# x in two loads of 1 MB and the first two weight slabs as one pair

## The diff under test

x is loaded as two pairs of tiles, 1 MB each, with rows of 8 KB, and the first two slabs as one pair like the later ones. The order is x 0 and 1, slabs 0 and 1, x 2 and 3, slabs 2 and 3. Seven issues become four. Whoever waited for a tile or a single slab now waits for its pair. The host lays x out to match.

```diff
--- before.py
+++ after.py
@@ -188,9 +188,8 @@
         ps = [ctx.enter_context(nc.psum_tensor(f"bank{b}", [P, C], F32)) for b in range(8)]
 
         s_slab = [sem(f"slabs_landed{n}") for n in range(RING // GROUP)]
-        s_first = [sem(f"first_slab{n}_landed") for n in range(GROUP)]
         s_last = [sem(f"last_slab{n}_landed") for n in range(GROUP - 1)]
-        s_x = [sem(f"x_tile{j}_landed") for j in range(NT)]
+        s_x = [sem(f"x_tiles{2 * j}_{2 * j + 1}_landed") for j in range(NT // 2)]
         s_pa, s_pb, s_pr, s_pk = (sem(f"{n}_landed") for n in ("parameters_a", "parameters_b", "rows", "key_angles"))
         s_id, s_iota = sem("identity_made"), sem("numbers_made")
         s_spread, s_gains = sem("rows_spread"), sem("rows_spread_copied")
@@ -235,9 +234,6 @@
 
         @block.sync
         def _(sp):
-            def first_load(s):
-                sp.dma_start(raw[:, s, :], one_slab(s)).then_inc(s_first[s], 16)
-
             def group_load(s):
                 if s >= RING:
                     sp.wait_ge(s_used, s - RING + GROUP)
@@ -245,14 +241,11 @@
                              slabs[s // GROUP].rearrange("p (a n) -> p a n", a=GROUP)).then_inc(s_slab[s % RING // GROUP], 16)
 
             def x_load(j):
-                sp.dma_start(x_tok[:, j, :], x_all[j]).then_inc(s_x[j], 16)
+                sp.dma_start(x_tok[:, 2 * j:2 * j + 2, :], x_all[j].rearrange("p (t n) -> p t n", t=2)).then_inc(s_x[j], 16)
 
             x_load(0)
-            first_load(0)
+            group_load(0)
             x_load(1)
-            first_load(1)
-            x_load(2)
-            x_load(3)
             group_load(2)
             sp.dma_start(pb[:, :], par_b).then_inc(s_pb, 16)
             for s in range(4, SLABS - GROUP, GROUP):
@@ -283,12 +276,10 @@
         def _(pe):
             def landed(s):
 
-                if s < GROUP:
-                    pe.wait_ge(s_first[s], 16)
-                elif s >= SLABS - GROUP:
+                if s >= SLABS - GROUP:
                     pe.wait_ge(s_last[s - SLABS + GROUP], 16)
                 else:
-                    pe.wait_ge(s_slab[s % RING // GROUP], 16 * (s // RING + (s % RING >= GROUP)))
+                    pe.wait_ge(s_slab[s % RING // GROUP], 16 * (s // RING + 1))
 
             def own_slab(s, bank, lhs, first, last):
 
@@ -309,7 +300,7 @@
 
 
             def turn_x(t):
-                pe.wait_ge(s_x[t], 16)
+                pe.wait_ge(s_x[t // 2], 16)
                 for b in range(2):
                     if t >= 2:
                         pe.wait_ge(s_xg, 2 * (t - 2) + b + 1)
@@ -609,7 +600,7 @@
 
 
             for t in range(NT):
-                act.wait_ge(s_x[t], 16)
+                act.wait_ge(s_x[t // 2], 16)
                 if t >= 2:
                     act.wait_ge(s_sq, t - 1)
                 act.activation(sq[:, t % 2, :], x_tok[:, t, :], ACT.Square, accum_out=x_ss[:, t:t + 1]).then_inc(s_sq, 1)
@@ -1175,7 +1166,7 @@
             *(columns(a[n][0])[:, K_ORDER] for n in ("mlp_norm", "ple_norm")), off,
             blocks(p[mine]).reshape(P, -1), *tables], axis=1)
         in_maps.append({f"in_{k}": np.ascontiguousarray(v, dtype=np.float32) for k, v in {
-            "slabs": slabs.reshape(-1, GROUP, P, SLAB).transpose(0, 2, 1, 3).reshape(-1, P, GROUP * SLAB), "x_all": x[token_order(c)].reshape(NT, P, D),
+            "slabs": slabs.reshape(-1, GROUP, P, SLAB).transpose(0, 2, 1, 3).reshape(-1, P, GROUP * SLAB), "x_all": x[token_order(c)].reshape(NT // 2, 2, P, D).transpose(0, 2, 1, 3).reshape(NT // 2, P, 2 * D),
             "par_a": par_a, "par_b": par_b, "par_r": np.concatenate([par_r, *by_row], axis=1),
             "par_k": np.concatenate(keys, axis=1)}.items()})
     nc = bass.Bass("TRN2", target_bir_lowering=False, dynamic_dma_scratch_size=1024)
```

## The computation

```python
h = rms_norm(x, mix_norm)                 # x: 512 x 1024
proj = h @ w_in                           # attention q, k, v, retention q, k, v, gates
...                                       # attention, retention, gates, w_out
x = x + jnp.square(jax.nn.relu(hm @ w_up)) @ w_down
gate = jax.nn.sigmoid(rms_norm(x, ple_norm) @ w_ple_gate)
x = x + gate * (p_i @ w_ple)
```

## Baseline

| what | value |
|---|---|
| time before, median of 3 runs | 226.21 us (223.86 to 228.63) |
| the profiled execution: its time | 228.12 us |
| its span, slowest core | 226.6 us (cores 222.5 to 226.6) |
| TensorE busy, matmul | 196.4 us (87%) |
| VectorE, ScalarE busy | 65.4 us (29%), 37.7 us (17%) |
| read from HBM by a core | 69.40 MB |
| TensorE's waits for slabs at L297, both groups | 12.7 us |
| first tile of x landed | 5.8 us |
| last slab landed | 215.48 us |

### One profiled run, no edit

The page is one execution under the profiler, slowest core; times in us unless marked ns, Lnnn a source line. Parts: engine busy times, 40 slices in busy tenths (PEclk is TensorE's granted clock), DMA queues, the critical chain, the costliest instruction groups (busy, mean ns, idle before and its releaser), DMA issues.

```text
span 226.6 us, 3029 instructions; the slowest of 8 cores (222.5 to 226.6 us)
## 1 busy us (share of the span) xinstructions
PE 196.4 (87%) x1052; PEld 103.4 (46%) x1052; DVE 65.4 (29%) x211; ACT 37.7 (17%) x75; POOL 0.9 (0%) x8
## 2 busy tenths in 40 slices
PE   7399999999999999999996979999997667656880
PEld 7276963444546746877722333333332122111570
DVE  0220668887888230202071220000000000000453
ACT  0444009131027511000101010210020011000141
POOL 1000000000000000000000000000000000000000
PEclk9769999999999999999999999999999999999997
DMA  5899999999999999999999999999999999999701
GB/s 117 185 354 310 330 343 343 314 356 321 344 336 333 349 324 331 336 327 315 347 333 350 320 331 343 333 333 343 338 336 321 340 344 341 346 311 348 248 16 46
DMA packets 10866, 69.85 MB, mean 308 GB/s; under 512 B 1346, under 2 KB 1762, under 8 KB 2916
## 3 DMA queue, kind: packets, MB, share of 16 engines
q1 hardware_dynamic: 10512, 69.50, 92.2%
q10 hardware_dynamic: 340, 0.17, 0.3%
HBM read 69.40 MB, written 0.26 MB: 307 GB/s over the span
## 4 chain that ended last, share of the span: by engine, by line
PE 59%; DMA 32%; SPq 2%; DVE 2%; issue 2%; ACT 1%; DVEq 0%; ACTq 0%
DMA raw_slabs<-in_slabs 32%; PE bank L297 21%; PE bank L364 12%; PE bank L326 7%; PE bank L463 6%; PE bank L302 3%; SPq L244 2%; PE bank L586 2%; PE bank L431 2%; PE bank L485 2%; PE bank L373 2%; PE bank L407 1%; PE bank L450 1%; PE bank L340 0%; DVE x_gained L1034 0%
## 5 line engine op out<-in xcount | busy, mean ns | idle before, releaser
L297 PE MATMUL bank<-raw_slabs,x_gained 128*64 128x512 f32 x256 | 57.9, 596 | 4.3 <-DMA raw_slabs<-in_slabs 3.8
L297 PE MATMUL bank<-raw_slabs,x_all 128*64 128x512 f32 x128 | 30.0, 598 | 9.0 <-DMA raw_slabs<-in_slabs 8.9
L297 PEld LDWEIGHTS bank<-raw_slabs,x_gained 128*64 128x64 f32 x256 | 18.3, 137 | 37.4 <-issue 36.9
L364 PE MATMUL bank<-x_gained,raw_slabs 128*128 128x512 f32 x64 | 28.3, 595 | 0.0
L297 PEld LDWEIGHTS bank<-raw_slabs,x_all 128*64 128x64 f32 x128 | 9.0, 136 | 27.6 <-issue 27.6
L1065 DVE SCALAR_TENSOR_TENSOR x_gained<-bank,small,x_own 128x256 f32<-128x256 f32 x2 | 0.9, 480 | 69.7 <-PE bank L297 69.7
L326 PE MATMUL bank<-raw_slabs,x_gained 128*128 128x256 f32 x64 | 16.5, 415 | 3.9 <-DMA raw_slabs<-in_slabs 3.6
L364 PEld LDWEIGHTS bank<-x_gained,raw_slabs 128*128 128x128 f32 x64 | 11.8, 190 | 15.0 <-issue 15.0
L326 PEld LDWEIGHTS bank<-raw_slabs,x_gained 128*128 128x128 f32 x64 | 12.9, 207 | 6.9 <-issue 5.1
L463 PEld LDWEIGHTS bank<-work_b,x_all 128*128 128x128 f32 x128 | 14.4, 192 | 1.6 <-issue 1.6
L463 PE MATMUL bank<-work_b,x_all 128*128 128x128 f32 x128 | 14.8, 277 | 0.0
(11 more groups left out here) (157 smaller groups left out, 146.7 us busy)
## 6 DMA issues: line engine op xcount, KB each, us to landing
raw_slabs<-in_slabs SPq DMA_DIRECT2D x62, 1024.0 KB, 28.2
x_all<-in_x_all SPq DMA_DIRECT2D x4, 512.0 KB, 11.3
raw_slabs<-in_slabs SPq DMA_DIRECT2D x3, 512.0 KB, 11.4
raw_slabs<-in_slabs SPq DMA_DIRECT2D x2, 256.0 KB, 28.2
parameters_b<-in_par_b SPq DMA_DIRECT2D x1, 154.0 KB, 13.4
out_x<-x_own SPq DMA_DIRECT2D x1, 128.0 KB, 1.9
out_x<-x_own ACTq DMA_DIRECT2D x1, 128.0 KB, 2.1
key_angles<-in_par_k ACTq DMA_DIRECT2D x1, 18.0 KB, 9.7
```

What stands on the lines that cost most here:

```text
L297: m = pe.matmul(ps[bank][hh * TOK:(hh + 1) * TOK, :], lhs, raw[:, s % RING, hh * C:(hh + 1) * C], start=first, stop=last)
L364: m = pe.matmul(ps[2 + h % 2][:, :], raw[:, s % RING, k * P:(k + 1) * P], xg[:, k, :], start=k == 0, stop=k == KD - 1)
```

## Expected

The prediction took the stream of weights, not TensorE, to set the end. Of 2.25 us missing early, 0.6 us came back at once; an estimated gain of 1.7 us passes to the end, giving 224.5 us, range 221.5 to 228.

## Timing with the edit

New time over old: 1.0216, so slower.

| | before | after |
|---|---|---|
| median | 226.83 us (223.86 to 228.63, 6 runs) | 229.99 us (229.26 to 231.39, 6 runs) |
| ratio | | 1.0216, 95% interval 1.0116 to 1.0317 |
| slowest core's span in the profile | 226.6 us | 228.5 us |
| last slab landed, slowest core | 215.48 us | 217.31 us |
| TensorE busy, matmul | 196.4 us | 204.4 us |

The kernel became slower by 3.2 us. The ratio compares fast runs alone, in which neither die was held back at a lower clock, so it is not the quotient of the two medians, which is 1.014. The mean of the eight cores is on record for one execution of the kernel before only, the profiled one of 228.12 us: 224.6 us, against 225.6 us for the six of the changed kernel. The spread of the rows is a good mark for TensorE's position: from there to the end of the retention keys it has no wait of note, so that what it is late there it stays late.

The account below looks back on a forecast made before the run.

Parts of the forecast that it names:

- The first loads become quicker, worth 1.7 us: Stream's first 3 MB: 0.76 MB missing from 6 to 10 us, worth 2.25 us, less 0.6 us that came back at once.
- That gain passes to the last landing: End of the weight stream: the 1.7 us gained reaches the last landing; the 11 us behind it stay as they are.
- TensorE's later start stays hidden, since it waited 12.7 us for slabs anyway: TensorE's start: its delay counts only if TensorE comes to lack slack; it waited 12.7 us for slabs in the profile.
- The first use of slab 0 waited until 10.57 us anyway: First projection: it already waited for its slab until 10.57 us, so x and slab 0 arriving later stays hidden.
- The way to the other side: Kernel start: first slab 3 us later, first stage at half clock, slabs freed late, stream gaps: 231 us; over 2% slower 0.05.

## Afterwards

### Why the prediction was wrong

The forecast was 224.5 us, a gain of 1.7 us from 226.2; the kernel took 229.99 us against 226.83 before, a ratio of 1.0216 (1.0116 to 1.0317). The main cause: TensorE starts its long stretch of work 3.2 us later (19.4 us in place of 16.2, mean of eight cores). Of this, 2.4 us is its first use of a weight slab, which now waits for 2 MB instead of 1 MB, and 0.8 us the half clock at which it ran its first matmuls with that slab, now on all cores and before on five. On its way to 120 us nothing gives the lateness back. The ring of 17 MB is full by then, the stream of weights stands still until TensorE frees slabs, and the lateness comes out at the end almost one to one. This is shown on a second chip: with every load left as it was and TensorE only made to wait for pairs as in the change, the mean of the cores rose by 5.0 us for 5.0 us of lateness; the change itself gave 4.3 us for 4.0 there.

- **The first loads become quicker, worth 1.7 us: right in kind, and in size on the core that was read.** By 14 us one core had 3.33 MB in place of 2.80 MB, 1.6 us at the stream's rate. The mean of the eight cores gained 1.2 us, and on the second chip 0.6 us.
- **That gain passes to the last landing: wrong.** A lead of the stream is worth something only while the ring has room. The stream paused for 7.6 us of the stretch from 80 to 120 us on the slowest core of the changed kernel, and what it had gained at the start only made it reach the full ring sooner.
- **TensorE's later start stays hidden, since it waited 12.7 us for slabs anyway: the step that failed.** All of those waits lie behind 172 us. The point that decides lies at 103 to 120 us, where the ring is fullest, and there the waits say nothing; what counts is how many more microseconds of TensorE's lateness the ring can take. The profile of before had the stream at 0.99 of its engines from 80 to 120 us, at a granted clock of 1.00, and I took this for a stream that could not be held up. In a second profile of the same kernel on another chip, stretches at 0.81 took 72 to 104 us of each core's span, TensorE's matmuls were busy for 211.6 us in place of 196.4 (slowest cores), and the stream already paused for 6 us (share 0.92 from 60 to 140 us, mean of eight cores). The change raised this to 12 us.
- **The first use of slab 0 waited until 10.57 us anyway: misread.** That wait was no slack. It was for the landing of slab 0 itself, the very load that the change makes larger and puts behind 1 MB of x. And 10.57 us was one core, the second latest of the eight; the mean was 9.7 us and the earliest 8.4 us. All of them now wait until 11.0 to 13.1 us.
- **The way to the other side was the one that came.** It was told as a first slab 3 us late, a first stage at half clock, slabs freed late and gaps in the stream, 231 us, with a chance of 0.05 for slower by over 2%. The slab was used 2.4 us later, the half clock came on all eight cores and cost 0.8 us, and the gaps came. Whether the kernel is slower by over 2% the interval leaves open. The half clock is not needed for a loss: with 34 more transposes put into TensorE's work behind that point, 3.7 us, no wait and no load changed, the mean of the cores rose by 3.5 us.

The shape of the loads costs nothing by itself, only through what TensorE waits for. With only x in pairs the mean rose by 3.1 us for 2.8 us of lateness, with only the slabs as a pair by 4.3 us for 4.2 us. With the whole change kept but 7.3 us of TensorE's work ahead of the pause left out, the mean was 7.5 us below that of a kernel with about the same late start, though unevenly: 10.2 us on one die and 4.8 us on the other, where the stream had paused less. The clock of 0.81 is not the work of the change, as it stands in every profile of the two chips used for these runs, the kernel before among them. But the mean granted clock on the second chip was 0.899 with the change and 0.909 before, and how much of the 4.3 us that is stays open.

What also stays open is the size of the loss at a clock of 1.00. In the first profile of before, pairs of slabs issued at 103 to 108 us still took 11.0 us or more to land, against 4.7 to 6.4 us for one that finds the stream standing. By this estimate TensorE had some 6 us to spare, more than the 3.2 us, and the change might cost nothing there or even bring its 1 us or so. No run with the change had such a clock. The first profile of before had it and the profile of the change did not (0.98 and 0.94, means of the cores), so the 3.2 us between these kernels is not all shown to be the change's; the ratio of 1.0203 (1.0123 to 1.0283) on the second chip, with both kernels measured side by side, is.

### What to carry to other kernels

Where a ring of buffers stands between a stream and an engine that are nearly equal in pace, look for the point where the ring is fullest, and ask there how much lateness it can take; waits elsewhere are no slack for it. Here a fast first load was worth less than a small one: what the engine needs first should come first, in a piece no larger than that need. And a balance read from one profile holds only for the clock that this profile was granted.

### What the runs showed of the hardware

- The granted clock has a third value here, 0.81, and it comes and goes: in the changed kernel twice for 15 us on each of cores 0 to 3, and eight or nine times for 4 to 12 us on cores 4 to 7. Over a span it left 0.93 to 0.95 there, and on the chip where both kernels were profiled 0.89 to 0.92 before and 0.89 to 0.91 after. The Trainium skill, in "TensorE: Matmul & The Clock Gate", section "Seeing it yourself", tells of a peak-current limit that takes a whole die to 13/16 of the clock while several of its cores run dense matmuls. The value agrees. The die agrees in the changed kernel's first profile, where cores 0 to 3 start such a stretch within 0.8 us of each other; in the kernel before with 12 transposes more, on another chip, only pairs of cores agree, with 90 us of it on cores 0 and 1 and 120 us on cores 2 and 3. That it is held while the load lasts does not: between the stretches the clock was 1.00 with TensorE busy throughout, and in the first profile of before no core had it at all.
- Transposes of 128x128 in float32 follow each other in 0.11 us, though each is listed with 273 ns: 34 of them moved the next group by 3.7 us. To cost a group of matmuls, take the distance between the starts of two groups, not count times mean.
- The first four matmuls with slab 0 took 1.97 us at a granted clock of 1.00 and up to 3.75 us where it fell to 0.50. Of the kernel before, in the first profile, the three cores at 1.00 had waited 1.1 to 2.0 us ahead of them, the other five 2.0 to 3.6 us. In the changed kernel they took 3.5 to 3.75 us on all eight cores, whose TensorE had stood still twice, on core 6 for 2.96 us for x and for 1.88 us for the slab.
- A paused stream costs no rate afterwards: from 160 to 200 us it ran at 340 to 346 GB/s in both kernels on the chip where it had paused longest, against 335 to 339 GB/s at the same place in the first profile of before.
